# Second layer's attention: output weights multiplied raw in fp32, heads copied once, queries and logits in another order, five up chunks split in its course

**Profiler page.** How to read it: one execution, slowest core, us unless ns; L and a number is a source line. 1 busy time by engine, 2 the same in 40 slices (tenths; PEclk the granted TensorE clock), 3 DMA queues, 4 the chain that set the end, 5 groups by cost and what they waited for, 6 DMA issues and landing times.

```text
span 684.6 us, 10258 instructions; the slowest of 8 cores (677.7 to 684.6 us)
## 1 busy us (share of the span) xinstructions
PE 656.3 (96%) x3868; PEld 604.3 (88%) x3868; DVE 469.3 (69%) x710; ACT 340.9 (50%) x540; POOL 60.7 (9%) x76
## 2 busy tenths in 40 slices
PE   3999999999999899999999999999998888999997
PEld 2888888999999899989999999999998776888876
DVE  4564442788627876634578888666476888989887
ACT  4422221366525544303367665555255678777664
POOL 0065462500001000000200000000000000000000
PEclk9999999999999999999999999999999999999999
DMA  7854336288714744546974576767656985799980
GB/s 217 278 163 148 105 115 110 70 239 236 224 63 119 248 154 141 215 165 228 311 287 159 185 242 220 239 222 232 229 205 214 353 295 175 257 311 345 329 283 32
DMA packets 40497, 143.21 MB, mean 209 GB/s; under 512 B 4800, under 2 KB 5616, under 8 KB 40448
## 3 DMA queue, kind: packets, MB, share of 16 engines
q1 hardware_dynamic: 38160, 135.55, 60.3%
q0 software_dynamic: 2288, 7.00, 4.2%
HBM read 141.22 MB, written 1.31 MB: 208 GB/s over the span
## 4 chain that ended last, share of the span: by engine, by line
PE 84%; DVE 6%; DMA 3%; ACT 2%; issue 2%; POOL 1%; SPq 0%; DVEq 0%; ACTq 0%
PE ps L705 20%; PE ps L680 11%; PE ps L709 9%; PE ps L722 5%; PE ps L725 5%; PE ps L726 5%; PE ps L787 4%; PE ps L791 4%; PE ps L792 4%; PE ps L830 3%; PE ps L834 3%; PE ps L833 3%; DVE wl L1534 2%; DMA raw<-in_w_k 1%; DMA raw<-in_x_tok 1%
## 5 line engine op out<-in xcount | busy, mean ns | idle before, releaser
L1534 DVE TENSOR_TENSOR wl<-raw,wh 128x1024 fp32r<-128x1024 f32 x117 | 144.6, 1248 | 34.9 <-ACT wh L1163 34.1
L1163 ACT ACTIVATE wh<-raw 128x1024 fp32r<-128x1024 f32 x117 | 122.3, 1055 | 86.4 <-PE ps L705 69.7
L705 PE MATMUL ps<-xw,wh 128*128 128x384 f32 x376 | 108.2, 360 | 1.2 <-DVE wl L1534 1.2
L709 PE MATMUL ps<-xw,wl 128*128 128x192 f32 x376 | 94.2, 251 | 0.0
L705 PEld LDWEIGHTS ps<-xw,wh 128*128 128x128 f32 x376 | 70.5, 188 | 1.6 <-issue 1.4
L709 PEld LDWEIGHTS ps<-xw,wl 128*128 128x128 f32 x376 | 71.8, 191 | 0.2
L705 PE MATMUL ps<-h,wh 128*128 128x384 f32 x216 | 62.4, 361 | 0.0
L787 PE MATMUL ps<-xs,wh 128*128 128x512 f32 x128 | 51.9, 406 | 10.7 <-DVE xs L1555 10.5
L709 PE MATMUL ps<-h,wl 128*128 128x192 f32 x216 | 54.5, 252 | 0.0
L791 PE MATMUL ps<-xs,wh 128*128 128x512 f32 x128 | 51.4, 402 | 0.0
L792 PE MATMUL ps<-xs,wl 128*128 128x512 f32 x128 | 51.3, 401 | 0.0
(11 more groups left out here) (344 smaller groups left out, 1532.2 us busy)
## 6 DMA issues: line engine op xcount, KB each, us to landing
raw<-in_down SPq DMA_DIRECT2D x41, 512.0 KB, 4.7
raw<-in_up SPq DMA_DIRECT2D x35, 512.0 KB, 5.3
raw<-in_w_g SPq DMA_DIRECT2D x16, 512.0 KB, 4.7
raw<-in_x_tok SPq DMA_DIRECT2D x16, 512.0 KB, 4.8
raw<-in_w_v SPq DMA_DIRECT2D x16, 512.0 KB, 4.4
raw_window<-in_up SPq DMA_DIRECT2D x9, 512.0 KB, 5.2
raw_window<-in_down SPq DMA_DIRECT2D x9, 512.0 KB, 9.0
raw<-in_w_q SPq DMA_DIRECT2D x8, 512.0 KB, 5.2
```

The lines of the kernel that those rows point to most:

```text
L705: first = pe.matmul(ps[:, b, 0:2 * WIN], wh[s][:, w], x, start=k == 0, stop=False)
L709: mm = pe.matmul(ps[:, b, WIN:2 * WIN], wl[s][:, w], x[:, 0], start=False, stop=k == chunks * KT - 1)
L1163: act.activation(wh[slot][:], raw[r][:], ACT.Copy).then_inc(raw_hi, 1)
L1534: dv.tensor_tensor(lo, src, hi.bitcast(F32), ALU.subtract).then_inc(raw_lo, 1)
```

**Old kernel.**

| | us |
|---|---|
| median of 3 runs | 688.89 (687.26 to 690.12) |
| profiled execution, its own time | 686.38 |
| its span, slowest core | 684.6 (cores 677.7 to 684.6) |
| TensorE busy | 656.3 (96%) |
| VectorE busy | 469.3 (69%) |
| ScalarE busy | 340.9 (50%) |

**Task.**

```python
q, k, v = jnp.split(x @ w_in, [D_MODEL, D_MODEL + kvw], axis=-1)
...
logits = jnp.einsum('bnikgd,bnjkd->bnkgij', q, kb).astype(jnp.float32)
...
logits = jnp.where(valid[None, :, None, None, None, :], logits + bias, NEG_INF)
...
probs = jax.nn.softmax(jnp.concatenate([logits, sink], axis=-1), axis=-1)[..., :-1]
o = jnp.einsum('bnkgij,bnjkd->bnikgd', probs.astype(vb.dtype), vb).reshape(B, S, D_MODEL)
return o @ w_out
...
x = layer_norm(alpha * x + h, ln_mix_g[i], ln_mix_b[i])
x = layer_norm(alpha * x + sq_relu_mlp(x, mlp_w1[i], mlp_w2[i]), ln_ffn_g[i], ln_ffn_b[i])
```

**Modification.** The eight chunks of `swa_o` become direct. `ot`, the heads, is kept once in fp32 rather than as a high and a low half, and VectorE's `heads_lo` goes away. Three of the second query job's four chunks now come after the logits of groups 0 and 1, one before. The splits of the second query job come ahead of the first query copy. The output products, transpositions and heads of groups 1 to 3 alternate in another order, and the chunks 0 to 4 of `up1` are split among the steps of attention.

```diff
-    return chunk[0] in ("w_o", "ple_w0", "gate0", "swa_kv") or (chunk[0] == "up0" and chunk[1] < FIRST)
+    return chunk[0] in ("w_o", "ple_w0", "gate0", "swa_kv", "swa_o") or (chunk[0] == "up0" and chunk[1] < FIRST)
...
-        ot = wide("ot", 12 * D, [P, KT, 2, OWN], F32R)
+        ot = wide("ot", 12 * D, [P, KT, OWN])
...
+            def w_direct(b, left, end):
+
+                w = direct_chunk()
+                for a in range(2):
+                    mm = pe.matmul(ps[:, b, :], left(a), w[:, a * HALF:(a + 1) * HALF], start=False, stop=end and a == 1)
+                    if a == 0:
+                        release(mm)
+                owed[0] += 1
+                return mm
...
-            def swa_out(g):
-
-                pe.wait_ge(ot_lo, g + 1)
-                for c in range(2):
-                    mm = w_form(outs[c], 1, lambda kv: own(ot, kv * GROUPS + g), begin=False, end=g == GROUPS - 1)
...
+            def swa_out(g, c):
+
+                pe.wait_ge(ot_done, g + 1)
+                mm = w_direct(outs[c], lambda kv: ot[:, kv * GROUPS + g, :], g == GROUPS - 1)
...
             residual(0)
             turn_query(0)
+
+            b = bank(("swa_q", 1))
+            w_form(b, 1, lambda k: own(xw1, k), end=False)
             for g in range(2):
                 logits(g)
-
-            query(1)
+            w_form(b, 3, lambda k: own(xw1, 2 + k), begin=False).then_inc(bank_full[b], 1)
+            residual(1)
             turn_probs(0)
             turn_query(1)
             heads(0)
-            residual(1)
             for g in range(2, GROUPS):
                 logits(g)
+            for c in range(2):
+                swa_out(0, c)
             turn_probs(1)
-            swa_out(0)
             heads(1)
             turn_probs(2)
-            swa_out(1)
+            for c in range(2):
+                swa_out(1, c)
+            heads(2)
             turn_probs(3)
-            heads(2)
+            swa_out(2, 0)
             heads(3)
-            swa_out(2)
-            swa_out(3)
+            swa_out(2, 1)
+            for c in range(2):
+                swa_out(3, c)
...
-            def heads_hi(g):
...
+            def heads_out(g):
+                job = ("heads", g)
+                act.activation(ot[:].rearrange("p (kv g) s -> p kv g s", kv=2)[:, :, g, :],
+                               ps[:, full(act, job), 0:2 * OWN].rearrange("p (kv s) -> p kv s", kv=2), ACT.Copy).then_inc(ot_done, 1)
...
-            first_out = NTH["swa_o", 0]
-            split(NTH["swa_q", 5])
+            first_up = NTH["up1", 0]
+            split(NTH["swa_q", 7])
             query(0)
-            split(last_chunk(("swa_q", 1)))
             warm(ACT.Exp)
             exps(0)
-            exps(1)
-            split(first_out)
             query(1)
             turned_probs(0)
-            split(first_out + 1)
-            heads_hi(0)
-            split(first_out + 2)
+            heads_out(0)
+            exps(1)
             exps(2)
+            split(first_up)
             turned_probs(1)
+            heads_out(1)
             exps(3)
-            heads_hi(1)
-            split(first_out + 3)
             turned_probs(2)
-            split(AHEAD[first_out + 1])
+            split(first_up + 1)
+            heads_out(2)
             turned_probs(3)
-            heads_hi(2)
-            heads_hi(3)
-            split(NTH["up1", 0])
+            split(first_up + 2)
+            heads_out(3)
+            split(first_up + 4)
...
-            split(NTH["swa_q", 5])
+            split(NTH["swa_q", 7])
...
-            split(NTH["swa_q", 6])
             queries_out(0)
...
-            def heads_lo(g):
...
             maxima(0)
             maxima(1)
-            split(NTH["swa_q", 7])
             scaled_probs(0)
+            queries_out(1)
+            maxima(2)
             scaled_probs(1)
-            split(first_out)
-            queries_out(1)
-            split(first_out + 1)
-            maxima(2)
-            heads_lo(0)
             maxima(3)
             scaled_probs(2)
-            split(first_out + 2)
-            heads_lo(1)
+            split(first_up)
             scaled_probs(3)
-            split(AHEAD[first_out + 1])
-            heads_lo(2)
-            heads_lo(3)
-            split(NTH["up1", 0])
+            split(first_up + 4)
```

More of the change, by code:

```diff
@@ L154, in job_plan @@
     jobs += [("swa_o", c) for c in range(2)] + [("q_turn", 0)]
-    jobs += [("logits", g, kv) for g in range(2) for kv in range(2)]
-    jobs += [("swa_q", 1), ("p_turn", 0), ("q_turn", 1), ("heads", 0)]
+    jobs += [("swa_q", 1)] + [("logits", g, kv) for g in range(2) for kv in range(2)]
+    jobs += [("p_turn", 0), ("q_turn", 1), ("heads", 0)]
     jobs += [("logits", g, kv) for g in range(2, GROUPS) for kv in range(2)]
-    jobs += [("p_turn", 1), ("heads", 1), ("p_turn", 2), ("p_turn", 3), ("heads", 2), ("heads", 3)]
+    jobs += [("p_turn", 1), ("heads", 1), ("p_turn", 2), ("heads", 2), ("p_turn", 3), ("heads", 3)]
     jobs += [("x2_turn", 0), ("x2_turn", 1), ("up1", 0), ("x2_turn", 2), ("x2_turn", 3)]
@@ L456, in build @@
         v_turned, q_out, qw_done = sem("v_turned"), sem("q_out"), sem("qw_done")
-        max_done, exp_done, scale_done, pt_done, ot_hi, ot_lo = (
-            sem(n) for n in ("max_done", "exp_done", "scale_done", "pt_done", "ot_hi", "ot_lo"))
+        max_done, exp_done, scale_done, pt_done, ot_done = (
+            sem(n) for n in ("max_done", "exp_done", "scale_done", "pt_done", "ot_done"))
         acc_set, mv_done, sd_done, x_normed, xt_hi, xt_lo, rescaled = (
@@ L975, in query_left @@
                 return own(xw1, k)
-            def query(c):
-                b = bank(("swa_q", c))
-                w_form(b, 4, query_left if c == 0 else lambda k: own(xw1, k)).then_inc(bank_full[b], 1)
             def turn_query(c):
@@ L1012, in heads @@
                 mm.then_inc(bank_full[b], 1)
-            def swa_out(g):
-                pe.wait_ge(ot_lo, g + 1)
-                for c in range(2):
-                    mm = w_form(outs[c], 1, lambda kv: own(ot, kv * GROUPS + g), begin=False, end=g == GROUPS - 1)
-                    if g == GROUPS - 1:
-                        mm.then_inc(bank_full[outs[c]], 1)
-            query(0)
+            def swa_out(g, c):
+                pe.wait_ge(ot_done, g + 1)
+                mm = w_direct(outs[c], lambda kv: ot[:, kv * GROUPS + g, :], g == GROUPS - 1)
+                if g == GROUPS - 1:
+                    mm.then_inc(bank_full[outs[c]], 1)
+            b = bank(("swa_q", 0))
+            w_form(b, 4, query_left).then_inc(bank_full[b], 1)
             for c in range(2):
@@ L1391, in query @@
                 job = ("swa_q", c)
-                split(last_chunk(job))
                 b = full(act, job)
@@ L1418, in turned_probs @@
                 act.sem_inc(free(job), 1)
-            def heads_hi(g):
-                b = full(act, ("heads", g))
-                act.activation(ot[:].rearrange("p (kv g) h s -> p kv g h s", kv=2)[:, :, g, 0, :],
-                               ps[:, b, 0:2 * OWN].rearrange("p (kv s) -> p kv s", kv=2), ACT.Copy).then_inc(ot_hi, 1)
-            first_out = NTH["swa_o", 0]
-            split(NTH["swa_q", 5])
+            def heads_out(g):
+                job = ("heads", g)
+                act.activation(ot[:].rearrange("p (kv g) s -> p kv g s", kv=2)[:, :, g, :],
+                               ps[:, full(act, job), 0:2 * OWN].rearrange("p (kv s) -> p kv s", kv=2), ACT.Copy).then_inc(ot_done, 1)
+                act.wait_ge(ot_done, g + 1)
+                act.sem_inc(free(job), 1)
+            first_up = NTH["up1", 0]
+            split(NTH["swa_q", 7])
             query(0)
-            split(last_chunk(("swa_q", 1)))
             warm(ACT.Exp)
             exps(0)
-            exps(1)
-            split(first_out)
             query(1)
             turned_probs(0)
-            split(first_out + 1)
-            heads_hi(0)
-            split(first_out + 2)
+            heads_out(0)
+            exps(1)
             exps(2)
+            split(first_up)
             turned_probs(1)
+            heads_out(1)
             exps(3)
-            heads_hi(1)
-            split(first_out + 3)
             turned_probs(2)
-            split(AHEAD[first_out + 1])
+            split(first_up + 1)
+            heads_out(2)
             turned_probs(3)
-            heads_hi(2)
-            heads_hi(3)
-            split(NTH["up1", 0])
+            split(first_up + 2)
+            heads_out(3)
+            split(first_up + 4)
             def root(n):
```

**Outcome.** Run time went down by 0.77%.

The changed kernel takes 682.96 us (median of 8 runs) against 688.35 us of the kernel before in the same series (8 runs). The ratio is 0.9923, with a 95% interval of 0.9900 to 0.9946: 5.3 us faster, between 3.7 and 6.9 us. The ratio and its interval leave out one much longer execution of each kernel (767.14 us before, 715.01 us after), which belongs to a second, slower state of the chip; the medians are over all eight.

What follows compares the result with a forecast made beforehand. Bound: TensorE plus its in-order queue's waits on VectorE. Attention gains 6.9 - 2.6 - 2 = 2.3 us, early up splits 1.7 us, together 4.0 us: from 688.9 to 684.9 us, range 681.0 to 689.0 us.

Steps and rivals of the forecast that it cites:

- the stretch that was named: End of the first query job to end of the second layer's first norm, 526.65 to 566 us: where the change acts.
- the time between the two query copies: In attention, query copy to query copy: 2.0 us of wait and 1.7 us of low clock won, together 3.7 us.
- the up splits: Next stage after attention: five up chunks split early remove its first waits, about 1.7 us of 14.0 us.
- the rest of attention: After the second query copy: 3.2 us of waits gone, 2.6 us of products and 2 us of new waits added.
- The raw products: Output product: 0.86 us per raw product of 512 columns against 0.69 us for three split ones; sixteen add 2.6 us.
- The wait for the scaled queries: TensorE's wait for the query copy, queued behind a weight split: 2.0 us, to be filled by second-query-job products.
- lost clock: Right after the query wait, TensorE ran 7.6 us at a mean clock of 0.78; removing this was worth 1.7 us.
- Filling the wait with a chunk of products: The second query job's first chunk now fills TensorE's query wait of 2.0 us, before the logits.
- waits gone: TensorE's attention waits removed: 2.5 us for low halves and 0.7 us of the 1.4 us for splits.
- new waits: In attention, about 2 us of added waits on probability copies that stand behind exponentials on ScalarE.
- The strongest way to the other side: Late weight transfers make three up splits in the softmax chain stall probabilities 2 us each: 691 us; slower 0.11.

**Why the prediction was right, and where its terms were off.**

The forecast was faster by 4.0 us, to 684.9 us; measured were 5.3 us (3.7 to 6.9), of which the marks in the trace place 4.6 us in the stretch that was named. The direction and the place were right. That the size came out so near is in part luck, since errors cancel: the time between the two query copies gave 0.3 us less than forecast, the up splits 0.8 us less, the rest of attention 1.7 us more. The forecast also added its parts up as if each stood alone, and the runs of single parts show that they do not.

**The main cause.** Two weight splits of the second query job were moved ahead of the query copies in VectorE's order. This is where 3.4 us of the 4.6 us come from: the time from the first query copy to the second was 11.6 to 12.1 us and is 8.3 to 8.5 us. With the whole change but those two splits put back, it was 11.6 us, and the kernel took 0.9998 of the time before (0.9982 to 1.0015). Yet the early splits win nothing alone: with only the query part added to the kernel before it took 1.0022 (1.0002 to 1.0043). Neither do the raw output weights and single heads, which take eight splits and four low halves out of VectorE's order: with them alone it took 0.9996 (0.9976 to 1.0015). The whole change, which also has the early up splits and a new order of the output products, gave 0.9923. The time from the first query copy to the end of attention shows how the parts join: 34.8 to 35.4 us before, 36.0 to 36.9 us with the query part alone, 34.6 to 35.2 us with the output part alone, 31.2 to 31.4 us with the whole change. With the query part alone the logits were ready earlier, but VectorE then met the output splits sooner, and TensorE waited 4.1 us for a low half behind two of them.

What lets the gain through is only argued. Two placements of split output weights were tried with the early query splits, one in the old order of output products (1.0022) and one in the new (1.014), and both gave the time back; a better one may exist. And no run joins the early query splits and the raw output weights in the old order, so the new order may hold a share of the gain. In the old order, with the query part alone, TensorE waited 1.1 us for the probabilities of group 1. In the changed kernel it works on four output products until they are there (start, length, instruction):

```profile
539.34 1.98 PE L735 MATMUL ps<-raw_window,ot 128*128 128x512 f32 x4
541.16 1.88 PE L735 MATMUL ps<-raw_queries,ot 128*128 128x512 f32 x4
542.88 0.60 PE L744 MATMUL ps<-idt,prob 128*128 128x128 f32 x4
```

**The raw products.** Forecast were 0.86 us for a raw fp32 product of 512 columns, worked out from the 192-column ones, and 2.6 us more than split products for sixteen (at 0.17 us each they are 2.7 us). Eight records, four products, took 3.44 us: 0.86 us. A split triple takes 0.69 us. The Trainium skill's page "FP8 and Floating Point Precision", section "TensorE Precision Notes", states that true fp32 makes four passes through the array; the trace nearly agrees, with 0.86 us, 3.7 times the 0.23 us of one fp32r product of the same width.

**The wait for the scaled queries.** The forecast took 2.0 us of it for won, plus 1.7 us of lost clock, 3.7 us. The interval between the two query copies shrank by 3.4 us, so the sum was near, but its second term was another thing. On core 0 the old kernel kept its full clock behind the same wait (granted clock 1.00 from 525.50 to 534.00 us), yet met a second wait (start, length, instruction, idle before and its releaser):

```profile
525.51 1.26 PE L992 MATMUL ps<-kt,qw 64*128 64x128 f32 x16 [1.97 <-DVE qw L1939]
526.70 0.51 PE L722 MATMUL ps<-wh,xw 128*128 128x512 f32 x1
527.04 0.39 PE L725 MATMUL ps<-wl,xw 128*128 128x512 f32 x1
...
531.97 0.50 PE L722 MATMUL ps<-wh_spin,xw 128*128 128x512 f32 x1 [0.82 <-DVE wl_spin L1534]
```

On core 6 the granted clock was 0.58 from 531.40 to 535.50 us, with products every 0.43 us, the pace of the lower level. The slow products hid that second wait; the first product on the last chunk starts without idle time:

```profile
530.16 1.26 PE L992 MATMUL ps<-kt,qw 64*128 64x128 f32 x16 [1.97 <-DVE qw L1939]
531.36 0.75 PE L722 MATMUL ps<-wh,xw 128*128 128x512 f32 x1
531.90 0.63 PE L725 MATMUL ps<-wl,xw 128*128 128x512 f32 x1
...
537.20 0.40 PE L722 MATMUL ps<-wh_spin,xw 128*128 128x512 f32 x1
```

The old interval was 11.6 or 11.7 us on four cores and 12.1 us on the other four, so the lower clock cost 0.4 to 0.5 us, and on half of the cores only. On the four others a wait of 0.8 us for the last split took the same place; that split stood behind the maxima of two groups on VectorE. Filling the wait with a chunk of products, which the forecast named as what ends it, is worth about 0.8 us: with the products' old order and the splits still early the interval was 9.1 to 9.4 us rather than 8.3 to 8.5.

**The rest of attention.** Forecast: 3.2 us of waits gone, 2.6 us of products and 2 us of new waits added, a loss of 1.4 us. Measured: a gain of 0.3 us. Three sizes were off. TensorE's idle time there fell from 3.71 to 1.54 us, so 0.5 us of old waits had been left out, and the new waits are 1.5 us, not 2. Of these, 1.3 us stand where they were forecast, behind the probability copies: the longest, 0.99 us, ends at 544.47 us, right after ScalarE's copy at 544.36 us. And not all of the 2.6 us of products came on top: TensorE's busy time grew by 1.8 us; why it was no more is not shown.

**The up splits.** Forecast 1.7 us, measured 0.9 us: from the end of attention to the first relu copy 11.1 to 11.2 us before and 10.3 to 10.4 us after. With the up splits put back late it was 11.1 to 11.2 us again. The 1.7 us was the whole slack of a 14 us window, and part of that slack lies in the norm (TensorE still waits 0.4 and 0.3 us there) and in later splits (0.6 us), which the change leaves.

**The strongest way to the other side**, late transfers of weights that raw use holds longer, did not come about: after the change no wait of TensorE from 500 to 610 us ends with a DMA. An up split did stand right ahead of a probability copy once, before the wait of 0.99 us; with the up splits put back late that wait was 0.73 us, so the stall was 0.3 us and not 2.

**What to carry to other kernels.**

Where one in-order engine prepares operands and also sits in a dependency chain, look at which preparations stand between two links of the chain, and try to move them ahead of it: two instructions of 1.2 us at a bad place cost 3.2 us here, while a chunk of products put into TensorE's wait was worth 0.8 us. A part that measures as nothing may still be needed, since time won early can be lost again at the next step of the same engine, as the query part alone lost its 3.4 us; try the pairs, not only the single parts. When a wait and a lower clock follow each other in a trace, look for a core that kept its clock before booking both: what lies behind may take the same time.

**What the runs showed of the hardware.**

The same wait of 1.97 us left TensorE at its full clock on four cores and at the lower one on four others, in one execution. The paces were 0.23 and 0.43 us for 512 columns. The Trainium skill's page "TensorE: Matmul & The Clock Gate", Part 1, states two levels, 1.2 and 2.4 GHz; 512 columns divided by these two clocks are, as an estimate, 0.427 and 0.213 us. The slower pace agrees, the faster is 8% longer.

A raw fp32 product leaves two records in the trace, so counts of records of raw and split products can't be compared one to one: sixteen raw products show as 32 records, and 48 split ones as 48.
